# Output weights in one transfer, expert loads right behind it, and three groups of four experts in place of two

**Profiler page.** How to read it: one execution, slowest core, us unless ns; L and a number is a source line. 1 busy time by engine, 2 the same in 40 slices (tenths; PEclk the granted TensorE clock), 3 DMA queues, 4 the chain that set the end, 5 groups by cost and what they waited for, 6 DMA issues and landing times.

```text
span 837.4 us, 13566 instructions
## 1 busy us (share of the span) xinstructions
PE 810.7 (97%) x5526; PEld 490.3 (59%) x5526; DVE 414.2 (49%) x1043; ACT 173.8 (21%) x337; POOL 30.7 (4%) x89
## 2 busy tenths in 40 slices
PE   9999999999999999999999889999999999999995
PEld 7657777777667767767453443553554455355462
DVE  6377899864549676327643404412431441342503
ACT  3342011336421331014110111110111111011113
POOL 0000301600010000000000000000000000000000
PEclk9999999999999999999999999999999999999999
DMA  7323254232533502999999999999999999999994
GB/s 297 102 79 103 77 170 151 78 137 100 184 114 105 179 27 66 367 424 423 419 421 409 426 427 425 427 427 429 425 428 429 427 427 426 427 428 428 419 412 183
DMA packets 31776, 248.10 MB, mean 296 GB/s; under 512 B 3648, under 2 KB 4928, under 8 KB 18272
## 3 DMA queue, kind: packets, MB, share of 16 engines
q1 hardware_dynamic: 31568, 246.68, 72.9%
q10 hardware_dynamic: 144, 0.52, 0.2%
HBM read 242.27 MB, written 4.92 MB: 295 GB/s over the span
## 4 chain that ended last, share of the span: by engine, by line
PE 81%; DMA 8%; DVE 7%; ACT 2%; issue 1%; DVEq 0%; SPq 0%
PE psum L1252 29%; PE psum L662 13%; PE psum L1188 5%; PE psum L1301 5%; PE psum L673 5%; DMA sb_arena<-w_gu 4%; PE psum L1135 4%; DMA sb_spare<-w_gu 3%; PE psum L1106 2%; DVE sb_arena L1905 1%; DVE sb_arena L1902 1%; PE psum L1333 1%; PE psum L986 1%; PE psum L1182 1%; PE psum L1277 1%
## 5 line engine op out<-in xcount | busy, mean ns | idle before, releaser
L1252 PE MATMUL psum<-sb_arena 128*64 128x512 f32 (+1 forms) x1184 | 238.6, 593 | 3.4 <-DMA sb_arena<-w_gu 2.9
L1252 PEld LDWEIGHTS psum<-sb_arena 128*64 128x64 f32 (+1 forms) x1184 | 76.4, 130 | 150.9 <-issue 142.4
L662 PE MATMUL psum<-sb_arena 128*128 128x313 f32 (+2 forms) x480 | 127.2, 423 | 0.1
L2380 DVE TENSOR_TENSOR sb_arena<-sb_arena,psum 128x512 f32<-128x512 f32 x14 | 9.6, 688 | 204.2 <-PE psum L1252 204.2
L662 PEld LDWEIGHTS psum<-sb_arena 128*128 128x128 f32 x480 | 90.2, 190 | 34.5 <-issue 2.3
L2364 DVE TENSOR_TENSOR sb_arena<-sb_arena,psum 128x288 f32<-128x288 f32 x104 | 46.4, 454 | 60.2 <-PE psum L1301 57.8
L673 PE MATMUL psum<-sb_arena 128*128 128x288 f32 x256 | 67.6, 414 | 0.0
L1252 PE MATMUL psum<-sb_constant,sb_arena 128*64 128x512 f32 (+1 forms) x144 | 63.6, 593 | 4.0 <-DMA sb_spare<-w_gu 3.2
L1252 PE MATMUL psum<-sb_spare,sb_arena 128*64 128x512 f32 (+1 forms) x144 | 63.5, 594 | 0.0
L673 PEld LDWEIGHTS psum<-sb_arena 128*128 128x128 f32 x256 | 46.8, 190 | 17.7 <-issue 5.7
L2373 DVE STREAM_TRANSPOSE sb_arena<-sb_arena 32x64 f32<-32x64 f32 (+1 forms) x224 | 54.9, 245 | 2.9
(11 more groups left out here) (430 smaller groups left out, 876.0 us busy)
## 6 DMA issues: line engine op xcount, KB each, us to landing
sb_arena<-w_gu SPq DMA_DIRECT2D x44, 2048.0 KB, 34.6
sb_arena<-w_dn SPq DMA_DIRECT2D x18, 2048.0 KB, 35.5
sb_arena<-w_gu SPq DMA_DIRECT2D x16, 1024.0 KB, 20.8
sb_arena<-w_in SPq DMA_DIRECT2D x30, 512.0 KB, 3.5
sb_constant<-w_gu SPq DMA_DIRECT2D x6, 2048.0 KB, 30.3
sb_spare<-w_gu SPq DMA_DIRECT2D x6, 2048.0 KB, 34.8
sb_arena<-w_dn SPq DMA_DIRECT2D x20, 512.0 KB, 12.8
sb_arena<-w_gab SPq DMA_DIRECT2D x16, 512.0 KB, 3.6
```

The lines of the kernel that those rows point to most:

```text
L662: last = mm(bk(n % 2, N)[:, first_col(n):], w_ring[n % 2][:, k, :], (xw if n < 2 else xnT)[:, k, first_col(n):], start=(k == 0), stop=(k = ...
L1252: last = mm(bank[b][own_, :], rows[:, k, own_], weights(s, k), start=(k == 0), stop=(k == of - 1))
```

**Timings so far.**

| what | before |
|---|---|
| time, median of 3 runs | 841.42 us (840.33 to 841.88) |
| the profiled execution's span | 837.4 us |
| TensorE busy | 810.7 us (97%) |
| VectorE busy | 414.2 us (49%) |
| DMA rate in 40 us windows from 500 to 780 us | 425 to 428 GB/s |
| moved by DMA in all | 248.10 MB |

**Reference program.**

```python
merged = sigmoid(gA) * (yA @ w_oA) + sigmoid(gB) * (yB @ w_oB)   # w_oA, w_oB: 512 x 1024
h = h + merged @ w_o                                              # 1024 x 1024
xt = rmsnorm(h)
# top group of 4, then top 2 of its 8 experts -> gate[token, expert]
for e in range(32):                                               # 1024 x 512, 1024 x 512, 512 x 1024
    y += gate[:, e:e+1] * ((silu(xt @ wg[e]) * (xt @ wu[e])) @ wd[e])
out = rmsnorm(h + y)
```

**Patch.** Of the w_oB tiles, the first two still go through the ring of three small buffers, and the other six come in one transfer into an expert home, the first down home. The order of the ring of homes is turned so that this home's first expert load comes later. The waits between the loads of the first two groups are regrouped: six expert loads stand before the last two tiles of w_o. The groups become 13: two pairs, a four (ranks 24 to 27), eight pairs (ranks 4 to 19), a four (ranks 20 to 23) and the four at the end (ranks 28 to 31). VectorE computes three more small operations behind the flag.

```diff
+RING_OA = KD + 2
+WIDE = 16
...
-        ring = [down_homes[0], *gate_homes, *up_homes, down_homes[1], constant[:, spent:spent + HOME], spare[:, :], at(slot_at, HOME), at(behind, HOME)]
-        SIZES = (2, 2, 4, *[2] * 10, 4)
+        w_ob_ahead = down_homes[0][:, 0:(2 * KD - RING_OA) * T4 * P].rearrange("p (j k c) -> p j k c", k=T4, c=P)
+        ring = [*gate_homes, up_homes[1], up_homes[0], down_homes[1], constant[:, spent:spent + HOME], down_homes[0], spare[:, :], at(slot_at, HOME), at(behind, HOME)]
+        SIZES = (2, 2, 4, *[2] * 8, 4, 4)
...
-        FIRST_RANK = (0, 2, 24, *range(4, 24, 2), 28)
+        FIRST_RANK = (0, 2, 24, *range(4, 4 + WIDE, 2), 20, 28)
...
                 for i in range(first, end):
-                    if i >= KD + 3:
-                        sp.wait_ge(S["ob_mm"], i - KD - 2)
-                    elif i >= 3:
+                    if i >= 3:
                         sp.wait_ge(S["oa_mm"], i - 2)
...
-            load_oa(4, 2 * KD)
+            load_oa(4, RING_OA)
             sp.wait_ge(S["ch_y_sb"], 2 * NC)
-            load_part(0, 0, (0,))
+            sp.dma_start(w_ob_ahead.rearrange("p j k c -> p j (k c)"), dram["w_oab"][RING_OA - KD:, :, 1].rearrange("j p k c -> p j (k c)"))\
+              .then_inc(S["ld_x1"], 16)
             sp.wait_ge(S["sm_sb"], 2 * NSEQ)
             sp.dma_start(dram["gdn_s"], SW).then_inc(S["st_gdn"], 16)
             sp.wait_ge(S["ch_st_sb"], 2 * NC)
             sp.dma_start(dram["gdn_p"], Sg[:, (NC - 1) % 2]).then_inc(S["stores"], 16)
 
+            load_part(0, 0, (0, 1))
+            load_part(0, 1, (0,))
             sp.wait_ge(S["head_sum"], 4)
-            load_part(0, 0, (1,), 1)
-            load_part(0, 1, (0,))
+            load_part(0, 1, (1,), 1)
+            sp.wait_ge(S["stores"], 16 * 5)
+            sp.wait_ge(S["yB"], HG)
+            load_part(1, 0, (2, 3))
             for j in (6, 7):
                 sp.wait_ge(S["proj_done"], WO_T + j - 5)
                 sp.dma_start(w_ring[j % 2], dram["w_o"][j]).then_inc(S[f"ld_w{j % 2}"], 16)
-            load_part(0, 1, (1,), 1)
-            load_part(1, 0, (2,))
-            sp.wait_ge(S["stores"], 16 * 5)
-            sp.wait_ge(S["yB"], HG)
-            load_part(1, 0, (3,), 1)
+            sp.wait_ge(S["ob_mm"], KD)
             load_part(0, 2, (0,))
+            sp.wait_ge(S["op_merge"], 2 * KD)
+            load_part(1, 1, (2,))
             sp.wait_ge(S["proj_done"], WO_T + 6)
             load_part(0, 2, (1,), 1)
-            sp.wait_ge(S["op_merge"], 2 * KD)
-            load_part(1, 1, (2,))
             sp.wait_ge(S["xt_tr"], 6)
             load_part(1, 1, (3,), 1)
...
                 n = KD + i
-                pe.wait_ge(S[f"ld_oa{n % 3}"], 16 * (n // 3) + 16)
-                weights = oa_ring[n % 3]
+                if n < RING_OA:
+                    pe.wait_ge(S[f"ld_oa{n % 3}"], 16 * (n // 3) + 16)
+                    weights = oa_ring[n % 3]
+                else:
+                    pe.wait_ge(S["ld_x1"], 48)
+                    weights = w_ob_ahead[:, n - RING_OA]
...
             TS(flag, flag_f, CAP + 0.5, None, ALU.is_gt).then_inc(S["flag"], 1)
+            TS(key[:, 4:E], taken[:, 0, 4:E], B32 + 0.5, None, ALU.is_gt)
             step(TT(m2, m2, m1, ALU.subtract))
+            step(V.tensor_reduce(gm[:, 0:1], key[:, 4:E], AX.X, ALU.add))
+            step(STT(flag_f, gm[:, 0:1], CAP / (WIDE + 0.5), flag_f, ALU.mult, ALU.max))
```

More of the change, by code:

```diff
@@ L604, in load_by_rank @@
                 sp.wait_ge(S[product], n)
-                for landing, q in (("ld_dn1", slice(0, 1)), ("ld_second", slice(1, 2)), ("ld_third", slice(2, 3)), ("ld_fourth", slice(3, 4))):
+                for landing, q in ((f"ld_dn{LAST % 2}", slice(0, 1)), ("ld_second", slice(1, 2)), ("ld_third", slice(2, 3)), ("ld_fourth", slice(3, 4))):
                     for s, e in enumerate(experts):
@@ L1351, in sparse @@
                 up = lambda s, k: home(LAST, 1, s)[:, k, :]
-                pe.wait_ge(S["ld_half_up"], 16 * 6 + LAST_LANDED)
+                pe.wait_ge(S["ld_half_up"], 16 * 4 + LAST_LANDED)
                 project(LAST, 1, xe, up, range(0, 4), KD)
                 keep_warm(16, 4)
-                pe.wait_ge(S["ld_up1"], landed_by(LAST, 1))
+                pe.wait_ge(S[f"ld_up{LAST % 2}"], landed_by(LAST, 1))
                 project(LAST, 1, xe, up, range(4, KD), KD).then_inc(S["sp_up"], 1)
@@ L1364, in sparse @@
                 keep_warm(14, 4)
-                pe.wait_ge(S["ld_dn1"], landed_by(LAST, 2))
+                pe.wait_ge(S[f"ld_dn{LAST % 2}"], landed_by(LAST, 2))
                 down_quarter(0)
@@ L1370, in sparse @@
                 add_piece(0)
-                pe.wait_ge(S["ld_third"], 16 * 5 + LAST_LANDED)
+                pe.wait_ge(S["ld_third"], 16 * 3 + LAST_LANDED)
                 down_quarter(2).then_inc(S["sp_dn"], 1)
                 add_piece(1)
-                pe.wait_ge(S["ld_fourth"], 16 * 5 + LAST_LANDED)
+                pe.wait_ge(S["ld_fourth"], 16 * 3 + LAST_LANDED)
                 down_quarter(3).then_inc(S["sp_dn"], 1)
```

**Predicted.** The prediction took DMA and TensorE to bind the second half, with the expert weights (201 MB at about 427 GB/s) deciding from there. 841.42 - 1.9 (TensorE's lag) gave about 839.6 us, range 837.4 to 841.9.

**Effect.** Run time stayed within half a per cent, up by 0.22%.

The changed kernel took 842.01 us (median of 20 runs, 839.96 to 844.62) against 840.33 us for the kernel before (20 runs, 837.56 to 842.37): 1.0022 times as long, 95% interval 1.0014 to 1.0030. I had forecast 839.6 us. Taken again beside the last experiment, the same kernel came to 840.89 us against 840.81: 1.0005 (0.9993 to 1.0016). So the change gains nothing. The first comparison shows a loss of a fifth of a per cent; the second neither shows it nor, with its wider interval, excludes a smaller one. The profiled execution of the first comparison has a span of 842.8 us and was the longest of its 20 runs, so what it shows has to be held against other traces.

A forecast was written before the change was run, and what follows sets the result against it.

The forecast's parts named there:

- the early start: Start of the expert loads: first load out near 322 us instead of 336.13, worth almost nothing.
- the saved products: Two pairs become a four: TensorE saves some 29 us, most of it turning into waiting for weights.
- the lag of 1.9 us that should go: End of the kernel: TensorE's lag of about 1.9 us behind the last weights disappears; the 11.4 us behind it stay.
- the way to the other side: Before 390 us: single transfer or last two output-weight tiles land some 4 us late, stalling TensorE: 843.5 us; slower given 0.11.

The follow-up runs named there:

- the last experiment: Changed kernel with the last two w_o tiles ahead of three of six expert loads and 24 instead of 16 idle products: 841.60 us against 840.81, 1.0010.

**Why the prediction was wrong.**

**The main cause: the stream of expert weights sets the end, and the kernel before already met it without a lag.** From the start of the w_oB product to the last up product it took 479.3 us before. It took 480.97 and 479.5 in the two traces of the changed kernel, 479.6 with the new load order alone and 478.6 with the new groups alone. "The last up product" is here the second half of the last group's up product, and in all eight traces it starts within 0.1 us of the landing of its weights: 805.32 us for 805.28 before, 805.13 for 805.08 with the new groups alone, 808.98 for 808.93 in the first trace of the changed kernel. With the groups alone the kernel ran in 0.9996 (0.9985 to 1.0008) of the time before: TensorE then idles 5.42 and 11.10 us inside the new four. So less work on TensorE could not bring the end forward, and the changed kernel took 842.01 us against 840.33, not the 839.6 that I forecast.

**Right: the early start is worth nothing.** The prediction said that the ten homes (2 MB buffers) fill up and that the next load waits until the first expert products free one. The DMA fell to 0.71 and 0.45 busy between 384 and 400 us, and the first load into a freed home went out 1.91 us after the first expert product in both kernels. So some 6.7 us (29% and 55% of two 8 us windows) of the 10.4 us by which the loads began earlier went by with no transfer. With the new load order alone the kernel took 1.0012 (1.0000 to 1.0024) of the time before.

**Right: most of the saved products become waiting.** Of the some 29 us that a four in place of two pairs saves on TensorE, 23.45 us came back as waits for weights in the first trace of the changed kernel.

**Wrong: the lag of 1.9 us that should go.** The step took the weights as landed about 824 us, because the DMA was 0.62 busy at 822 to 824, and TensorE as 1.9 us behind, since the last quarter of the last down product began at 825.99. That share is a mean over 16 engines, and packets still moved until 825.2 us. The landing of the last quarter stands in the trace of the kernel before at 825.6 us, 0.4 us after the last of its packets and 0.4 us before its product. The windows of that kernel (us, then busy us of each engine, TensorE's clock, DMA share, GB/s):

```profile
824.00:825.00 1.00, 0.69 (x3) 0.28 (x4) 0.00 (x0) 0.29 (x2) 0.00 (x0) 1.00 0.23 90
825.00:826.00 1.00, 1.00 (x8) 0.62 (x12) 0.60 (x2) 0.74 (x3) 0.00 (x0) 1.00 0.01 4
```

The Trainium skill says on this point, in "DMA: Bandwidth & Descriptors", section "Why a DMA increments its semaphore by 16 and not by 1", that the engines of a transfer finish independently, and that only the full count means that all has landed. This trace agrees: the share fell to 0.23 and 0.01 while the landing was still to come, at 825.6 us. The lag was not there upstream either. The waits of the kernel before, from 796 us on (who waited for whom: us in total, times, longest), hold this one, of the weight load of the last up product:

```profile
PEld psum L1252 <- DMA sb_arena<-w_gu: 0.2, 1, 0.2
```

and its timeline shows, ahead of that product, only idle products (L1333; matmuls on constants whose results nobody reads), which hid the wait:

```profile
801.48 3.84 PE L1333 MATMUL psum<-sb_constant 128*128 128x128 f32 x32
805.32 3.65 PE L1252 MATMUL psum<-sb_arena 128*32 128x512 f32 x32
```

TensorE looked busy up to 805.32 us and was waiting for weights all the same. It had waited openly further up, too: 2.66 us at 479.89 and 3.22 us at 490.21 in the kernel before. From the last up product a serial chain of 20.67 us leads to the last quarter, in the kernel before and in three of the altered kernels to the hundredth, so the 0.4 us by which the last quarter's product trails its weights are no lag that saved products could remove. The term was 0, not 1.9 us. The sum also started from 841.42 us, a median of three; over 20 runs the kernel before takes 840.33.

**Half right: the way to the other side.** The prediction named a stall of 4 us, on the single transfer of w_oB tiles or on the last tiles of w_o behind six expert loads. Waits are there, inside the w_oB product and in front of a tile of w_o, but together they are 0.4 to 0.7 us: from the w_oB product to the first expert product TensorE takes 64.90 to 65.23 us in four traces with that order, and 64.51 or 64.52 in three of the four with those tiles ahead of some of the loads; in the fourth it takes 65.72, with the clock at 0.57 from 378 to 382 us.

**Not settled: the rest of the 0.22%.** The first comparison gave 1.0022 (1.0014 to 1.0030), the second of the same kernel 1.0005 (0.9993 to 1.0016). Beside these waits, two things were seen in some traces. The last quarter of weights held up its product, by 0.82 us in the second trace of the changed kernel and by 0.40 us in the one with 24 instead of 16 idle products ahead of the last up product. And in one of the four traces of the new groups with 16 idle products, the last up product ran at a lower clock, 5.34 us for 3.65; that can have cost at most 0.8 us there, because the last quarter of weights landed only at 830.56 us and its product began at 831.34. With the tiles of w_o ahead and 24 idle products together, the kernel came to 1.0010 (0.9995 to 1.0025), so neither was shown to be the remaining cost. It stays open.

**What to carry to other kernels.**

Where two engines both look full, ask at the last stage which of them the other waits for, and look for filler work: an idle product that keeps TensorE at work fills the gap in which a wait would show. Here only the 0.2 us wait of the weight load, and the landing 0.04 us before the product, gave it away. Read the arrival of data from the landing of the transfer that the product needs, not from the mean busy share of the DMA engines. Removing work from the engine that is not behind yields waiting, and here the waiting lay between weights that came at 427 GB/s with the DMA busy throughout.

**What the runs showed of the hardware.**

The granted clock, as a share of full speed, fell also with TensorE busy. In the first trace of the changed kernel it was 0.51 at 222 to 224 us, about the lower of its two levels, with TensorE busy for all 2.00 us of that window and of the one before it; eight matmul instructions took 3.90 us there and 2.21 in the kernel before, where the clock was 1.00, although the same small matmuls over 4 partitions stood just ahead in both. The change does not touch that stage. A lower mean clock also goes with longer executions: of 35 runs of the kernel before, the four longest (842.60 to 843.68 us) have a mean clock of 0.991 to 0.993, and the four shortest (838.72 to 839.40 us) one of 0.995 to 0.997.

After long waits for weights it was lower in every trace with the new four: after waits of 6.49 and 10.67 us, in the first trace of the changed kernel, the first matmul instructions took 1.06 to 1.08 us, against 0.59 or 0.60 later in the same product. "TensorE: Matmul & The Clock Gate" of the Trainium skill, section "HAM oscillation — how this bites in real kernels", describes such a drop behind waits for data, and this trace agrees. A short wait is not a sure sign: 2.03 us stood before a product at the lower clock, 2.57 us before one at full clock. Inside the four the lower level, 1.2 for 2.4 GHz, had no price that the times show: with the new groups alone the clock was at 0.76 from 726 to 746 us, and the kernel was level with before.
